# Softmax weighting and two copies of an attention loop, on VectorE instead of GpSimd and ScalarE

### What is the reference?

```python
p_cmp = masked_softmax(lg_c + token_bias(bias_a, dist_c), dist_c >= 0)
o_cmp = jnp.einsum('bghqc,bcgd->bqghd', p_cmp.astype(dt), vc_c)
...
p_s = masked_softmax(lg_s + bias_s, (dist_s >= 0)[:, :, None])
o_slc = jnp.einsum('bghqk,bgqkd->bqghd', p_s.astype(dt), vs_g)
...
p_w = masked_softmax(lg_w + token_bias(bias_a, dist_w), valid_w)
o_win = jnp.einsum('bghql,blgd->bqghd', p_w.astype(dt), vwin)
o_a = g[..., 0:1] * o_cmp + g[..., 1:2] * o_slc + g[..., 2:3] * o_win
...
m = jnp.maximum(lg_b.max(axis=-1, keepdims=True), sink)
e = jnp.exp(lg_b - m)
p_b = e / (e.sum(axis=-1, keepdims=True) + jnp.exp(sink - m))
o_b = jnp.einsum('bghql,blgd->bqghd', p_b.astype(dt), vbw)
```

### What does the change do?

The eight multiplications of probabilities by their factor, the two copies of the next queries, and the two copies of a pair's outputs out of PSUM are issued by VectorE. Factor and multiplication become one sequence on VectorE, in which the factor's last step is waited for, and the semaphore `att_fac` is gone. The first query copy comes after the wait for the bias. In a pair, the query copies stand behind unit 0, the copy of the previous pair's second output behind unit 1, and that of the pair's own first output at its end. The loop's counts of semaphore steps follow, and the counter of `att_out` begins at one.

```diff
--- before.py
+++ after.py
@@ -481,33 +481,6 @@
                 if n or j >= 4:
                     pool_eng.wait_ge(*at("mod_used", MOD_EARLY + n * MOD_UNITS + j - 3))
                 pool_eng.dma_start(mod["late"][:, j % 4], w_mod[:, 2 * j:2 * j + 2, (10 + n) * MB:(11 + n) * MB]).then_inc(sem(f"mod_slot{j % 4}"), 16)
-
-        def q_in(i, past):
-            for k, col in enumerate((QA, QB)):
-                ins = pool_eng.tensor_copy(hyb["q_in"][:, k], p2[:, :, bass.ds(i * P + (col + P * past), P)])
-            ins.then_inc(sem("q_in"), 1)
-
-        def scaled(i, past, u):
-
-            t, br = UNITS[u]
-            n = {"cmp": (7, 15)[t]}.get(br, P * (t + 1))
-            pool_eng.wait_ge(*at("att_fac", at_unit(i, past, u + 1)))
-            p = hyb["p"][:, u % 4, :, 0:n]
-            pool_eng.tensor_tensor(p, p, hst["sum"][:, u, :].unsqueeze(2).to_broadcast([P, 2, n]), ALU.mult).then_inc(sem("att_p"), 1)
-
-        def head_pair(i, past, more=True):
-            for u in range(NU):
-                scaled(i, past, u)
-                if u == 0 and more:
-                    pool_eng.wait_ge(*(at("att_turned", at_unit(i, past, -3)) if past else at("q_turned", 1)))
-                    q_in(i, past + 1)
-
-        pool_eng.wait_ge(*at("kv_twice", 1))
-        q_in(0, 0)
-        head_pair(0, 0)
-        with pool_eng.Fori(0, 6) as i:
-            head_pair(i, 1)
-        head_pair(0, 7, False)
 
         def gather(table, g, r, n):
             pool_eng.wait_ge(*at(f"free{n % ROWS}", n // ROWS + 1))
@@ -808,25 +781,17 @@
         for u in range(2):
             softmax_exp(0, 0, u)
 
-        def attended(i, past, k, u):
-            act.wait_ge(*at("att_pv", at_unit(i, past, u + 2)))
-            act.copy(yT[:, bass.ds(i + (past + 8 * k), 1), :], ps[:, 6 + k, 0:T].unsqueeze(1)).then_inc(sem("att_out"), 1)
-
         def head_pair(i, past, more=True):
 
             for u in range(NU):
                 if u + 2 < NU or more:
                     softmax_exp(i, past, u + 2)
                 turned_out(i, past, u, more)
-                if u < 2 and past:
-                    attended(i, past - 1, u, NU - 2 + u)
 
         head_pair(0, 0)
         with act.Fori(0, 6) as i:
             head_pair(i, 1)
         head_pair(0, 7, False)
-        for k in range(2):
-            attended(0, 7, k, NU - 2 + k)
         act.wait_ge(*at("att_out", 17))
         act.dma_start(peer["keys"], a["peer_subkeys_2"].rearrange("s n d -> n s d")).then_inc(sem("keys_in"), 16)
         residual_evac(BLK["out2"], EVB["out2"], lambda i: raw_cols(3, i, 4 + 2 * (i % 2), vc("ffn_norm2", 0, 16)) if i < 3 else None)
@@ -1925,6 +1890,7 @@
 
         for k, name in enumerate(("att_exp", "att_turned", "att_pT", "att_pv", "att_out")):
             vec.memset(stat[:, 17 + k:18 + k], 0.0).then_inc(sem(name), 1)
+        link.n["att_out"] = 1
         vec.wait_ge(*at("evac_act", EVB["out2"] + 2))
         vec.wait_ge(*at("evac_vec", EVB["out2"] + 2))
         for i, col in enumerate(TWICE):
@@ -1979,33 +1945,51 @@
         def weigh(i, past, u):
 
             t, br = UNITS[u]
+            n = {"cmp": (7, 15)[t]}.get(br, P * (t + 1))
             vec.wait_ge(*at("att_exp", at_unit(i, past, u + 2)))
             s = hst["sum"][:, u, :]
             if br == "ban":
                 link(vec.tensor_tensor(s, s, hst["esink"][:, u, :], ALU.add))
-                link(vec.reciprocal(s, s), "att_fac", wait=False)
-            else:
+            link(vec.reciprocal(s, s))
+            if br != "ban":
                 gate = hst["gate"][:, 3 * t + ("cmp", "slc", "win").index(br), bass.ds(i * 2 + 2 * past, 2)]
-                link(vec.reciprocal(s, s))
-                link(vec.tensor_tensor(s, s, gate, ALU.mult), "att_fac", wait=False)
+                link(vec.tensor_tensor(s, s, gate, ALU.mult))
+            p = hyb["p"][:, u % 4, :, 0:n]
+            link(vec.tensor_tensor(p, p, s.unsqueeze(2).to_broadcast([P, 2, n]), ALU.mult), "att_p", wait=False)
 
         nb = UNITS.count((0, "ban")) + UNITS.count((1, "ban"))
+        def q_in(i, past):
+            for k, col in enumerate((QA, QB)):
+                ins = vec.tensor_copy(hyb["q_in"][:, k], p2[:, :, bass.ds(i * P + (col + P * past), P)])
+            link(ins, "q_in")
+
+        def attended(i, past, k, u):
+            vec.wait_ge(*at("att_pv", at_unit(i, past, u + 2)))
+            link(vec.tensor_copy(yT[:, bass.ds(i + (past + 8 * k), 1), :], ps[:, 6 + k, 0:T].unsqueeze(1)), "att_out")
 
         def head_pair(i, past, more=True):
             for u in range(NU):
                 weigh(i, past, u)
                 if u + 3 < NU or more:
                     row_max(i, past, u + 3)
+                if u == 0 and more:
+                    vec.wait_ge(*(at("att_turned", at_unit(i, past, -3)) if past else at("q_turned", 1)))
+                    q_in(i, past + 1)
+                if u == 1 and past:
+                    attended(i, past - 1, 1, NU - 1)
+            attended(i, past, 0, NU - 2)
 
         vec.wait_ge(*at("bias_in", 16))
+        q_in(0, 0)
         for u in range(3):
             row_max(0, 0, u)
         head_pair(0, 0)
         with vec.Fori(0, 6) as i:
-            link.begin(i, vec_chain=NU + 2 * nb + nb + (NU - nb), att_max=NU, att_fac=NU)
+            link.begin(i, vec_chain=NU + 2 * nb + NU + nb + (NU - nb), att_max=NU, att_p=NU, q_in=1, att_out=2)
             head_pair(i, 1)
         link.end(6)
         head_pair(0, 7, False)
+        attended(0, 7, 1, NU - 1)
         residual_add(BLK["out2"], EVB["out2"], None)
         link(vec.memset(stat[:, 22:23], 0.0), "x_done")
```

### What does the profiler show before the change?

The page is one execution under the profiler, slowest core; times in us unless marked ns, Lnnn a source line. Parts: engine busy times, 40 slices in busy tenths (PEclk is TensorE's granted clock), DMA queues, the critical chain, the costliest instruction groups (busy, mean ns, idle before and its releaser), DMA issues.

```text
span 3466.7 us, 25655 instructions
## 1 busy us (share of the span) xinstructions
PE 2878.5 (83%) x9302; PEld 1712.7 (49%) x9302; DVE 1490.9 (43%) x2220; ACT 452.7 (13%) x1036; POOL 928.7 (27%) x713
## 2 busy tenths in 40 slices
PE   5999987989999999999998997577776667666666
PEld 3443656578888885444448746233332222222222
DVE  5665265113210000000105505766666776777765
ACT  1000233021010100000105501000010011000000
POOL 2111100000000000000002303655556656665563
PEclk9999878899999999999997999798888887878888
DMA  9999331346544443444631046999999999999998
GB/s 379 395 401 348 107 94 37 121 148 252 199 151 154 148 157 134 157 147 156 208 115 60 27 146 265 420 387 417 377 404 422 422 422 421 411 422 422 421 422 353
DMA packets 232373, 922.71 MB, mean 266 GB/s; under 512 B 17819, under 2 KB 37475, under 8 KB 160355
## 3 DMA queue, kind: packets, MB, share of 16 engines
q0 software_dynamic: 99840, 637.57, 44.8%
q1 hardware_dynamic: 132181, 283.96, 23.8%
q10 hardware_dynamic: 272, 0.13, 0.0%
HBM read 918.41 MB, written 8.44 MB: 267 GB/s over the span
## 4 chain that ended last, share of the span: by engine, by line
PE 56%; DMA 25%; DVE 9%; POOL 4%; issue 3%; ACT 2%; POOLq 0%; DVEq 0%; SPq 0%; ACTq 0%
PE ps L1254 18%; DMA arena<-in_peer_v,proj 12%; PE ps L942 11%; PE ps L1280 9%; PE ps L1479 6%; DMA proj<-in_peer_v,proj 4%; DMA proj<-in_peer_u,proj 3%; DMA ring<-in_w_in 3%; PE ps L1063 3%; DMA arena<-in_w_mod 2%; POOL arena L514 2%; PE ps L1456 2%; PE ps L980 2%; DVE proj L2065 1%; POOL proj L514 1%
## 5 line engine op out<-in xcount | busy, mean ns | idle before, releaser
L1479 PE MATMUL ps<-proj,gates 128*128 128x512 f32 x992 | 572.7, 741 | 389.9 <-DMA proj<-in_peer_v,proj 270.7
L1254 PE MATMUL ps<-hT,ring 128*128 128x256 f32 x2816 | 608.2, 379 | 1.5 <-ACT hT L553 1.5
L1479 PEld LDWEIGHTS ps<-proj,gates 128*128 128x128 f32 x992 | 232.0, 242 | 727.3 <-issue 600.6
L1254 PEld LDWEIGHTS ps<-hT,ring 128*128 128x128 f32 x2816 | 535.0, 190 | 74.9 <-issue 2.2
L942 PE MATMUL ps<-ring,hT 128*128 128x512 f32 (+2 forms) x960 | 381.7, 559 | 9.4 <-DMA ring<-in_w_in 9.4
L2065 DVE CUSTOM_DVE_ANT_0 arena<-arena,yT 128x2048 f32<-128x2048 f32 x128 | 291.5, 2291 | 212.4 <-DMA arena<-in_peer_u,proj 211.9
L2065 DVE CUSTOM_DVE_ANT_0 proj<-proj,yT 128x2048 f32<-128x2048 f32 x128 | 292.2, 2292 | 125.3 <-DMA proj<-in_peer_u,proj 121.2
L1280 PE MATMUL ps<-ring,arena 128*128 128x512 f32 x704 | 304.1, 595 | 2.7 <-ACT arena L752 2.7
L514 POOL DMA_INDIRECT proj<-in_peer_u,proj x128 | 201.1, 1571 | 317.0 <-DVE proj L2058 153.9
L942 PEld LDWEIGHTS ps<-ring,hT 128*128 128x128 f32 x960 | 176.0, 195 | 214.8 <-issue 193.0
L1479 PE MATMUL ps<-arena,gates 128*128 128x512 f32 x512 | 237.2, 606 | 41.9 <-DMA arena<-in_peer_v,proj 41.6
(11 more groups left out here) (411 smaller groups left out, 2625.2 us busy)
## 6 DMA issues: line engine op xcount, KB each, us to landing
arena<-in_w_mod POOLq DMA_DIRECT2D x96, 1024.0 KB, 12.4
ring<-in_w_in SPq DMA_DIRECT2D x52, 1024.0 KB, 12.0
ring<-in_ffn_w_gate SPq DMA_DIRECT2D x44, 1024.0 KB, 5.1
ring<-in_ffn_w_up SPq DMA_DIRECT2D x44, 1024.0 KB, 5.0
ring<-in_ffn_w_down SPq DMA_DIRECT2D x44, 1024.0 KB, 4.8
ring<-in_w_out SPq DMA_DIRECT2D x32, 1024.0 KB, 5.4
ring<-in_peer_wq SPq DMA_DIRECT2D x16, 1024.0 KB, 10.7
ring<-in_w_in SPq DMA_DIRECT2D x16, 960.0 KB, 16.9
```

The lines of the kernel that those rows point to most:

```text
L1254: ins = pe.matmul(ps[:, 4 * m + f, 0:T], ring[:, s, k, P * f:P * (f + 1)], hT[:, KS * s + k, :], start=(s == 0 and k == 0), stop=(s == SLO ...
L1479: ins = pe.matmul(ps[:, 4 * t + b, :], diag[:, j, :], row_slots[n % ROWS][:, NB * b:NB * (b + 1)], start=(h == 0 and j == 0), stop=(h == H ...
```

### What were the times without the change?

| what | value |
|---|---|
| time, median of 3 (lowest to highest) | 3465.32 us (3460.67 to 3468.43) |
| the profiled execution, its time | 3468.43 us |
| its span in the profile | 3466.7 us |
| TensorE matmul busy, share of the span | 2878.5 us, 83% |
| VectorE busy | 1490.9 us, 43% |
| ScalarE busy | 452.7 us, 13% |
| GpSimd busy | 928.7 us, 27% |

### What happened to the run time?

Slower: a run takes 1.2% more time than it did.

| | before | after |
|---|---|---|
| median (lowest to highest) | 3464.75 us (3460.67 to 3468.43), 4 runs | 3505.91 us (3500.81 to 3507.80), 4 runs |
| span of the profiled execution | 3466.7 us | 3507.5 us |

The changed kernel is slower: ratio 1.0116, 95% interval 1.0099 to 1.0135, or 40 us (the medians lie 41.16 us apart).

A forecast was written before the change was run, and what follows sets the result against it. VectorE was taken to pace the loop beside TensorE: per pair 5.2 us work plus 0.7 gaps minus 1.3 slack, plus 0.5 end wait, is 5.1; eight pairs 41 us, start about 1: 3465 + 42 = 3507 us, range 3490 to 3522.

The forecast's parts named there:

- the pacemaker: Attention loop: VectorE, busy 10.67 of 14.09 us a pair in one chain, sets the pace beside TensorE, busy 13.64.
- The multiplications: On VectorE, per pair: three of 512 columns at 0.69 us, three of 256 at about 0.43, two small at about 0.19.
- The strongest way to no slowdown: Multiplications at the copies' rate, about 4 us a pair filling 3.4 idle, dropped GpSimd hop returning the rest: 3466 us; within 0.2%: 0.03.
- twelve further gaps: VectorE's chain in the loop: twelve more gaps between instructions at about 0.06 us each add 0.7 us a pair.
- slack that could be used up: VectorE's idle time in the loop: about 1.3 us a pair is real slack, subtracted from the added work.
- The copy at the pair's end: On VectorE at each pair's end: the copy also waits for the last value products, put at 0.5 us.
- The start: First query copy stands late in VectorE's order and delays the first transposes by about 1 us.
- a drop as a push upward: Attention loop: TensorE falling to its lower clock in a sparser loop would push towards a slowdown; no size given.
- The sum: Whole kernel: eight pairs at 5.1 us give 41 us, all reaching the end: 3507 us; slower 0.95.

### Why was the prediction right: VectorE paces the attention loop, and the loss is its added work plus one badly placed wait?

Before, a pair of heads took 14.09 us in the loop, with VectorE busy for 10.67 and idle for 3.42, most of that in gaps of its own chain of instructions. After, it takes 19.67 us. The main cause of the measured loss of 1.16% (interval 0.99 to 1.35%, 40 us) is the work moved to VectorE, 4.40 us more a pair; the rest is a wait of VectorE's ahead of one copy. Kernels with parts of the change build it up one step at a time, by the length of a steady pair:

| on VectorE | pair | step |
|---|---|---|
| nothing of the change | 14.09 us | |
| the eight multiplications, where no query copies run beside them on GpSimd | 16.39 us | +2.30 |
| and the query copies | 17.17 us | +0.78 |
| and the two output copies, both behind units of the next pair | 18.49 us | +1.32 |
| and the first output copy at the pair's own end (the change) | 19.67 us | +1.18 |

So 4.40 of 5.58 us are the moved work, and 1.18 the place of one copy. The 16.39 us may be set against the 14.09, though query copies run on GpSimd there: in the steady pairs before, VectorE's 2-column multiplications last 0.16 us as elsewhere. Taken in the other order, the multiplications come out the same: with all copies on VectorE, both output copies in the next pair, and the multiplications on GpSimd, a pair took 16.16 us, 2.33 less than 18.49. Eight times 5.58 would be 44.6 us; the loop as a whole lost 41.35. Between the additions to 14 columns, the first stretch grew by 3.47 us, the two in which TensorE's clock was or had just been low by 6.26 and 6.58, the four steady ones by 5.57 each, and the end of the loop by 2.76. By the code, the first pair has no previous outputs to copy and the last starts no further pair.

Point by point:

- **What bounds the loop.** The prediction took VectorE for the pacemaker, beside TensorE. That holds: halving the columns of each multiplication (the other half of the probabilities then has no factor), with the order of all instructions kept, shortened the pair by 1.05 us, and VectorE's busy time fell by 1.1; and with both output copies behind units of the next pair, no wait of VectorE's named another engine. But its busy time alone does not set the length: in the change it also stands still for TensorE once a pair, ahead of the end copy. For the kernel before, no run took work off VectorE; there the reading rests on what added work cost.
- **The multiplications.** The prediction priced them at 3.74 us a pair by other instructions of the same width. They last 3 x 0.692 + 3 x 0.425 + 0.19 + 0.17 = 3.71. The strongest way to no slowdown, that they run at the rate of the copies, fell: a multiplication of 256 columns took 425 ns, a copy of 256 between SBUF tiles 290, and one out of PSUM 425. The Trainium skill, "VectorE: DVE Perf Modes", section "The perf-mode tier table", says that float32 `tensor_tensor` runs at the plain rate, that a float32 copy within SBUF can run at twice it, and, under "Why PSUM operands drop a tier", that an operand in PSUM holds float32 to the plain rate. This trace agrees: of those three, the copy between SBUF tiles alone is faster.
- **Gaps and slack.** Here the prediction had two terms wrong. It added 0.7 us for twelve further gaps, but a multiplication is not waited for and overlaps the next instruction by about 0.08 us: moving the multiplications alone made VectorE's busy time 3.10 us longer (10.67 to 13.77), not 3.71. Counted over the whole change, the new instructions' own lengths are 5.14 us, and gaps and overlaps together come to 5.58 - 5.14 + 0.73 - 1.34 = -0.17 us. It took 1.3 us a pair for slack that could be used up. Of that, 0.73 was: the waits for scores vanished. The other 0.55, a wait at one place of VectorE's own chain in each pair, stood in the changed kernel and in each part of it at some 0.5 us a pair, and was no slack. With the multiplications alone, idle time fell by 0.80, and 3.10 - 0.80 is the step of 2.30.
- **The copy at the pair's end.** The prediction put its wait at 0.5 us. It was 1.34, and the end-of-pair placement cost 1.18 by the run that moved only that copy behind unit 0 of the next pair. With the gaps this is the step that was mis-sized most: 0.84 us too small, where the gaps were 0.87 too large. The place of the copy also hides other gains: with the multiplications given back to GpSimd and the copy left at the end, the pair fell by just 1.46 us, to 18.21, and VectorE's wait ahead of the end copy rose to 2.35; with the copy moved as well, it fell to 16.16.
- **The start.** The first transposes of the queries were to come about 1 us later. TensorE's idle time before them rose from 0.47 to 1.63 us. This lies ahead of the loop as counted here, in stages that came out 2.95 us shorter in all, so that it reached the end is not shown.
- **TensorE's clock.** The prediction named a drop as a push upward. It happened, and it was a side effect. The granted clock over the loop was 0.92 in the mean, 0.99 before. Windows view of the changed kernel, the stretch where it fell:

```profile
core 0: us, PE busy (x) PEld busy (x) DVE busy (x) ACT busy (x) POOL busy (x), PEclk, DMA share, GB/s
...
1876.00:1880.00 4.00, 2.55 (x18) 1.89 (x17) 2.79 (x9) 1.60 (x7) 0.00 (x0) 1.00 0.01 2
1880.00:1884.00 4.00, 2.91 (x10) 2.41 (x11) 3.43 (x13) 2.73 (x11) 0.00 (x0) 0.53 0.00 0
1884.00:1888.00 4.00, 4.00 (x17) 3.41 (x16) 3.65 (x10) 1.65 (x7) 0.00 (x0) 0.50 0.00 0
1888.00:1892.00 4.00, 4.00 (x28) 3.98 (x27) 2.91 (x10) 2.85 (x11) 0.00 (x0) 0.69 0.02 4
1892.00:1896.00 4.00, 3.66 (x26) 2.92 (x24) 0.95 (x5) 2.20 (x11) 0.00 (x0) 1.00 0.00 0
1896.00:1900.00 4.00, 2.20 (x14) 1.75 (x14) 2.96 (x12) 1.27 (x6) 0.00 (x0) 1.00 0.00 0
...
```

TensorE had been busy for 2.55 of the 4 us ahead; then the clock stood near 0.5, the 1.2 GHz level, for about 9 us and came back while it was busy throughout. The two pairs that this touches took 20.46 and 20.68 us instead of 19.67, 1.8 us together: VectorE waited 0.70 us for scores in the first and 2.34 instead of 1.34 ahead of the end copy in the second. From 1896 to 1900 TensorE was busy for less still, 2.20 of 4 us, and no fall followed, so what brings one about stays open. Elsewhere a clock of 0.91 left the length unchanged: 19.66 against 19.67 us at 1.00, and 18.21 against 18.20 with the multiplications on GpSimd.
- **The sum.** Predicted were 41 us for the loop and 3507 us in all; measured are 41.35 us and 3505.91. That the sum fits so closely is partly luck. Per pair, 5.1 us were forecast and 5.58 came: the end copy's wait was 0.84 too small and the slack 0.57 too large, which both shorten the forecast, and the gaps were 0.87 too large, which cancels most of that; counting the first and last pair as full ones made up for the rest.

### What carries over to other kernels?

Idle time of a helper engine is no reason to take work from it: GpSimd needed 1.04 us for a multiplication that VectorE does in 0.69, and yet the kernel lost, since GpSimd was waiting for others, and VectorE's idle time was mostly gaps of its own chain. Before moving work, count the receiving engine's gaps in its own chain as busy time, for here only the waits that named another engine were used up (0.73 of 3.42 us). An instruction that needs the end of an iteration was badly placed at the end of that iteration on the engine that paces the loop: behind the next iteration's first unit, the same copy cost 1.18 us less per round.

### What did the runs show of the hardware that was not expected?

With the multiplications alone on VectorE and the query copies on GpSimd, two of VectorE's instructions with two SBUF inputs grew while GpSimd copied: 0.16 to 0.40 us, and 0.69 to 0.84. The kernel before shows it more strongly, once, in its last pair: a multiplication of 2 columns that began on VectorE at 1966.26, 0.03 us after a GpSimd multiplication of 512 columns, lasted 1.02 us instead of 0.16, until that one's end; each kernel with the multiplications back on GpSimd has one such as well. The Trainium skill, "SBUF — State Buffer", section "SBUF: two separate sides", says that VectorE and GpSimd share one pair of ports under an exclusive lock, which a VectorE instruction with two SBUF inputs needs against a GpSimd instruction that reads SBUF. The trace agrees: the short multiplication ended at 1908.92, when the first of GpSimd's two copies of about 0.4 us, begun at 1908.51, was over; the longer one began with 0.30 us of the second copy left and grew by 0.15 only. So in that kernel the query copies cost the loop 0.40 us a pair on GpSimd, too (16.79 against 16.39), half of the 0.78 that they cost as VectorE's own work.
